# Expert rows added to x1 in DRAM by the stores themselves, with a new order of slots over partitions

## What was changed

The stores of an item's rows no longer write to ys: they add to xs, which holds x1, by an indirect DMA with an add. Since both rows of a token now go to one place, each store waits for the store before it. The weights of the router are applied when ScalarE copies the result to ey, by a factor for each slot (slot_w) that TensorE places by one-hot products as it places the row numbers. An unfilled slot's row number lies past the bound and its row is left out, as before. At the end only the sum is loaded back from xs, and the sums of the two rows on VectorE are gone.

The slots of an item lay over its 64 partitions in steps of eight (slot 0 on partition 0, slot 1 on partition 8); now they lie in steps of four within each 32 (slot 1 on partition 4, slot 8 on partition 1, slot 32 on partition 32).

Besides this, w_hi and w_lo change places in memory so that one half of the third expert buffer can be loaded one pair of products earlier; the first item's up product starts on the first half of its rows; the two products that served only to keep TensorE running (WARM_ROWS) are gone; gfin is loaded earlier and by another queue; a table load of ScalarE is asked for ahead of the end.

```diff
-        w_hi = [at(f"w_hi{s}", [P, 2, K, P], F32R, R0 + 16 * KB + 8 * KB * s) for s in range(2)]
-        w_lo = [at(f"w_lo{s}", [P, 2, K, P], F32R, R0 + 32 * KB + 8 * KB * s) for s in range(2)]
+        w_hi = [at(f"w_hi{s}", [P, 2, K, P], F32R, R0 + 16 * KB + 16 * KB * s) for s in range(2)]
+        w_lo = [at(f"w_lo{s}", [P, 2, K, P], F32R, R0 + 24 * KB + 16 * KB * s) for s in range(2)]
...
-        ys = nc.dram_tensor("ys", [2 * T, D], F32, kind="Internal").ap()
-        ys_halves = ys.rearrange("r (j f) -> (r j) f", j=2)
+        xs_halves = xs.rearrange("r (j f) -> (r j) f", j=2)
...
+            sp.wait_ge(S["mm_done"], 2 * PEND - 2)
+            load13(2, 2, 0)
             sp.wait_ge(S["x1_ready"], K // 2)
             store_x(0)
             sp.wait_ge(S["mm_done"], 2 * PEND)
-            load13(2, 2)
+            load13(2, 2, 1)
...
-            sp.dma_start(x_back[:, :, :], xs.rearrange("(t p) d -> p t d", p=P)).then_inc(S["x_back_ld"], 16)
+            sp.dma_start(gfin_sb[:, :], gfin.partition_broadcast(P)).then_inc(S["gfin_ld"], 16)
...
-                sp.dma_start(got[0][t][:, :], ys[t * P:(t + 1) * P, :]).then_inc(gathered[t], 16)
+                sp.dma_start(x_back[:, t, :], xs[t * P:(t + 1) * P, :]).then_inc(gathered[t], 16)
...
-                tile(mm[s][1], s, 1, m_hi, m_lo)
                 if q:
                     for m in (2 * q - 2, 2 * q - 1):
                         logits(m)
                         to_tokens(m)
+                tile(mm[s][1], s, 1, m_hi, m_lo)
...
-                last = nc.tensor.matmul(st[1][:, 0:RUNS], is_q[:, a, :], is_item[:, a, :],
+                last = nc.tensor.matmul(st[1][:, 0:RUNS], is_q[:, a, :], is_x[:, a, :],
...
-            for _ in range(WARM_ROWS):
-                nc.tensor.matmul(mm[0][1][:, :], ident, cst[:, 0:T], start=True, stop=True)
+            pe.wait_ge(S["found_ready"], 2)
+            for s in range(2):
+                at_s = slice(s * SLOTS, (s + 1) * SLOTS)
+                for a in range(2 * TT):
+                    for j in range(2):
+                        last = nc.tensor.matmul(mm[0][1][j * SLOTS:(j + 1) * SLOTS, s * RUNS:(s + 1) * RUNS],
+                                                is_q[:, a, at_s], is_w[:, a, :],
+                                                start=(a == 0), stop=(a == 2 * TT - 1))
+            last.then_inc(S["rows_ps"], 1)
...
+                    if first and k % 4 == 0:
+                        pe.wait_ge(S["first_rows"], k // 4 + 1)
...
-            pe.wait_ge(S["xgT_ready"], 1)
-            up_item(0, 0, None)
+            pe.wait_ge(w13_ld[0][0], FIRST)
+            up(0, 0, None, FIRST, True)
...
-                A(ey[s][:, :], mm[s][1][:, :], ACT.Copy).then_inc(S["y_copied"], 1)
+                A(ey[s][:, :], mm[s][1][:, :], ACT.Copy, scale=slot_w[:, s, ds(i, 1)]).then_inc(S["y_copied"], 1)
...
-            act.wait_ge(S["all_stored"], 1)
+            copy_y(n + 1, 1, stored, last_pair)
+
+            A(small[:, 3:4], eps_ln, ACT.Sqrt)
             for t in range(TT):
-                act.dma_start(got[1][t][:, :], ys[T + t * P:T + (t + 1) * P, :]).then_inc(gathered[t], 16)
-            for t in range(TT):
-                act.wait_ge(S["both_added"], t + 1)
+                act.wait_ge(gathered[t], 16)
...
-            def store(i, s):
+            def store(i, s, before):
+
 
                 n = 2 * i + s
+                pool.wait_ge(*before)
                 pool.wait_ge(S["y_rows"], n + 1)
                 pool.wait_ge(S["y_copied"], n + 1)
                 pool.sem_inc(S["y_store"], 1)
                 nc.gpsimd.indirect_dma_start(
-                    ys_halves, bass.IndirectOffsetOnAxis(ap=item_rows[s][:, :], axis=0), ey[s][:, :], None,
-                    bounds_check=4 * T - 1, oob_is_err=False).then_inc(y_st[s], 16)
+                    xs_halves, bass.IndirectOffsetOnAxis(ap=item_rows[s][:, :], axis=0), ey[s][:, :], None,
+                    bounds_check=2 * T - 1, oob_is_err=False, compute_op=ALU.add).then_inc(y_st[s], 16)
...
-            store(0, 0)
-            store(0, 1)
+            store(0, 0, (S["x_stored"], 32 * TT))
+            store(0, 1, (y_st[0], 16))
             with pool.Fori(1, pairs) as i:
                 store_rows(i, 0, 16 * i)
                 store_rows(i, 1, 16 * i)
                 fetch_pair(i + 2)
-                store(i, 0)
-                store(i, 1)
+                store(i, 0, (y_st[1], 16 * i))
+                store(i, 1, (y_st[0], 16 * i + 16))
...
-            for part, s in ((slice(0, SLOTS), 0), (slice(SLOTS, P), 1)):
-                TS(to_128[:, part].rearrange("p (a b) -> p a b", b=8),
-                   cst[:, C_Q:C_Q + SLOTS].rearrange("p (b a) -> p a b", b=8), float(s * SLOTS), None, ALU.add)\
-                    .then_inc(S["preset_done"], 1)
...
+            for s in range(2):
+                for h in range(0, SLOTS, 32):
+                    TS(to_128[:, s * SLOTS + h:s * SLOTS + h + 32].rearrange("p (e i) -> p e i", i=4),
+                       cst[:, C_Q + h:C_Q + h + 32].rearrange("p (i e) -> p e i", i=4), float(s * SLOTS), None, ALU.add)\
+                        .then_inc(S["preset_done"], 1)
+            dve.wait_ge(S["preset_done"], 8)
...
-            step(TTo(filled[:, :], st[1][:, 0:RUNS], slot_of[:, :], ALU.add))
-
-            step(TS(past[:, :], filled[:, :], float(T), -float(T), ALU.is_ge, ALU.mult))
-            step(TTo(row_x[:, :], past[:, :], filled[:, :], ALU.add))
+            step(TS(row_x[:, :], st[1][:, 0:RUNS], float(T), None, ALU.add))
...
+            step(TTo(is_w[:, :, :], is_item[:, :, :],
+                     over(wgts[:, :, :].rearrange("p k t -> p (k t)"), [P, 8, RUNS], 2), ALU.mult))
...
-            step(STT(row_y[:, :, :].rearrange("p s i -> p (s i)"), mm[1][1][:, 0:2 * RUNS], 2.0,
-                     half_of[:, :, :].rearrange("p s i -> p (s i)"), ALU.mult, ALU.add))
+            for j in range(2):
+                part = slice(j * SLOTS, (j + 1) * SLOTS)
+                step(TS(row_y[part, :, :].rearrange("p s i -> p (s i)"), mm[1][1][part, 0:2 * RUNS],
+                        2.0, float(2 * T + j), ALU.mult, ALU.add))
...
+            dve.wait_ge(S["rows_ps"], 3)
+            step(V.tensor_copy(slot_w[:, :, :].rearrange("p s i -> p (s i)"), mm[0][1][:, 0:2 * RUNS]))
+            dve.sem_inc(S["rows_ready"], 1)
             dve.wait_ge(S["rows_stored"], 16 * TT)
-            rows(0)
+            for half, there in ((0, S["xgT_half"]), (1, S["xgT_ps"])):
+                dve.wait_ge(there, 1)
+                k = slice(4 * half, 4 * half + 4)
+                TTo(xgT[:, k, :], tr[half][:, :, :], par[:, k, V_GF:V_GF + 1].to_broadcast([P, 4, P]), ALU.mult)\
+                    .then_inc(S["first_rows"], 1)
+            dve.wait_ge(S["first_rows"], 2)
+            dve.sem_inc(S["xgT_ready"], 1)
...
-            dve.wait_ge(S["x_back_ld"], 16)
-            for t in range(TT + 1):
-                if t < TT:
-                    dve.wait_ge(gathered[t], 32)
-                    for k in range(2):
-                        STT(x_back[:, t, :], got[k][t][:, :], wgt[k][:, t:t + 1], x_back[:, t, :], ALU.mult, ALU.add)\
-                            .then_inc(S["both_added"] if k else S["first_added"], 1)
-                        if k == 0:
-                            dve.wait_ge(S["first_added"], t + 1)
-                if t:
-                    dve.wait_ge(S["final_root"], t)
-                    V.reciprocal(rstd[:, t - 1:t], rstd[:, t - 1:t]).then_inc(S["final_inv"], 1)
-                    dve.wait_ge(S["final_inv"], t)
-                    STT(x_back[:, t - 1, :], x_back[:, t - 1, :], rstd[:, t - 1:t], gfin_sb[:, :], ALU.mult, ALU.mult)\
-                        .then_inc(S["fin_ready"], 1)
+            for t in range(TT):
+                dve.wait_ge(S["final_root"], t + 1)
+                V.reciprocal(rstd[:, t:t + 1], rstd[:, t:t + 1]).then_inc(S["final_inv"], 1)
+                dve.wait_ge(S["final_inv"], t + 1)
+                STT(x_back[:, t, :], x_back[:, t, :], rstd[:, t:t + 1], gfin_sb[:, :], ALU.mult, ALU.mult)\
+                    .then_inc(S["fin_ready"], 1)
```

More of the change, by code:

```diff
@@ L53 @@
 WARM = 4
-WARM_ROWS = 2
 CREDIT = 2
@@ L150, in build @@
         o = [R6 + 6 * KB]
-        kept_from = R7 - 1472
+        kept_from = R7 - 1632
         def small_tile(name, shape, dt=F32):
@@ L183, in build @@
         eidx = [small_tile(f"eidx{k}", [P, TT]) for k in range(2)]
-        wgt = [kept_tile(f"wgt{k}", [P, TT]) for k in range(2)]
+        wgts = small_tile("wgts", [P, 2, TT])
+        wgt = [wgts[:, k, :] for k in range(2)]
         ehots = small_tile("ehots", [P, 2, TT, E])
@@ L195, in build @@
         pq = small_tile("pq", [P, 2, TT])
-        value = small_tile("value", [P, 2, TT])
-        filled = small_tile("filled", [P, RUNS])
-        past = small_tile("past", [P, RUNS])
+        is_x = small_tile("is_x", [P, 2 * TT, RUNS])
+        is_w = small_tile("is_w", [P, 2 * TT, RUNS])
```

(113 more changed lines are left out.)

## The program it belongs to

```python
x = x + mixer_block(x, ...)                     # x1 below
h = rms_norm(x, norm_ffn)
# router: best of 4 groups, then the best 2 of its 8 experts, weights top_w
y[t] = sum over the 2 experts e of t: top_w * ((silu(h @ w1[e]) * (h @ w3[e])) @ w2[e])
x = x + y
out = rms_norm(x, norm_final)
```

## Where the time went without the edit

| what | value |
|---|---|
| time, median of 3 runs | 1185.64 us (1185.52 to 1188.31) |
| profiled execution, its own time | 1187.78 us |
| its span in the trace | 1186.0 us |
| TensorE matmul, busy | 1094.6 us (92%) |
| VectorE, busy | 450.1 us (38%) |
| ScalarE, busy | 287.6 us (24%) |
| GpSimd, busy | 409.6 us (35%) |
| DMA, moved in all | 287.99 MB, mean 243 GB/s |
| chain that ended last | TensorE 74%, DMA 16%, issue 3%, GpSimd 3%, VectorE 2% |

### Profiler output for the unedited kernel

One profiled execution on the slowest core, in us unless ns is written; L12 is line 12 of the kernel. 1 busy time (PEld: TensorE's weight loads), 2 busy tenths in 40 slices (PEclk: granted clock), 3 DMA queues, 4 the chain that ended last, 5 costly groups with the idle time before them and its releaser, 6 DMA issues.

```text
span 1186.0 us, 14613 instructions
## 1 busy us (share of the span) xinstructions
PE 1094.6 (92%) x4914; PEld 682.9 (58%) x4915; DVE 450.1 (38%) x703; ACT 287.6 (24%) x366; POOL 409.6 (35%) x382
## 2 busy tenths in 40 slices
PE   7999999999999999999999579997999997798890
PEld 5888888888788888888886323332333332232230
DVE  5999999544365235522212611100010110011005
ACT  6323332213454234423221301110111110010012
POOL 5454576456684355464451001110111111111110
PEclk8999999999999999999999679998999998899995
DMA  6223212221332233323347959999999999999966
GB/s 229 92 86 107 106 72 106 106 103 74 107 112 101 71 142 107 106 80 106 106 197 334 385 223 425 426 425 428 426 429 424 427 427 428 427 428 426 413 262 234
DMA packets 34879, 287.99 MB, mean 243 GB/s; under 512 B 6736, under 2 KB 6880, under 8 KB 15776
## 3 DMA queue, kind: packets, MB, share of 16 engines
q1 hardware_dynamic: 27824, 273.13, 56.9%
q0 software_dynamic: 6448, 12.36, 2.8%
q10 hardware_dynamic: 576, 2.10, 0.5%
HBM read 283.36 MB, written 15.73 MB: 252 GB/s over the span
## 4 chain that ended last, share of the span: by engine, by line
PE 74%; DMA 16%; issue 3%; POOL 3%; DVE 2%; ACT 1%; SPq 0%; POOLq 0%; DVEq 0%; ACTq 0%
PE mm L396 15%; PE mm L395 15%; PE mm L397 15%; PE mm L610 15%; DMA ew<-in_w 14%; PE mm L622 9%; POOL w_lo L922 2%; PE tr L595 1%; POOL sqv_sum L964 1%; DMA xg<-hs,row_x 1%; PE st L602 1%; PE st L521 1%; DVE x_back L1480 1%; DMA xt<-in_xT 1%; DMA got<-ys 1%
## 5 line engine op out<-in xcount | busy, mean ns | idle before, releaser
L922 POOL TENSOR_TENSOR w_lo<-w_raw,w_hi 128x512 fp32r<-128x512 f32 x216 | 281.9, 1336 | 240.6 <-ACT w_hi L686 240.6
L610 PE MATMUL mm<-ew,xgT 128*64 128x512 f32 x1152 | 263.6, 600 | 4.8 <-issue 4.6
L395 PE MATMUL mm<-h_hi,w_hi 128*128 128x512 f32 x576 | 225.5, 392 | 0.0
L396 PE MATMUL mm<-h_lo,w_hi 128*128 128x512 f32 x576 | 224.4, 390 | 0.0
L397 PE MATMUL mm<-h_hi,w_lo 128*128 128x512 f32 x576 | 224.4, 390 | 0.0
L622 PE MATMUL mm<-ew,eactT 128*64 128x512 f32 x576 | 143.8, 646 | 30.4 <-DMA ew<-in_w 29.5
L610 PEld LDWEIGHTS mm<-ew,xgT 128*64 128x64 f32 x1152 | 79.8, 138 | 159.0 <-issue 158.9
L1468 DVE TENSOR_TENSOR eup<-mm,esig 128x256 f32<-128x256 f32 x36 | 15.3, 425 | 402.7 <-ACT esig L871 402.7
L1156 DVE SCALAR_TENSOR_TENSOR tr<-zb_pad,par,tr 128x512 f32<-128x512 f32 x232 | 154.8, 755 | 0.0
L686 ACT ACTIVATE w_hi<-w_raw 128x2048 fp32r<-128x2048 f32 x54 | 103.2, 1911 | 112.3 <-PE mm L397 109.3
L395 PEld LDWEIGHTS mm<-h_hi,w_hi 128*128 128x128 f32 x576 | 108.2, 188 | 23.5 <-issue 0.7
(11 more groups left out here) (265 smaller groups left out, 1181.6 us busy)
## 6 DMA issues: line engine op xcount, KB each, us to landing
ew<-in_w SPq DMA_DIRECT2D x94, 2048.0 KB, 29.4
w_raw<-in_stream SPq DMA_DIRECT2D x54, 1024.0 KB, 4.8
ew<-in_w SPq DMA_DIRECT2D x8, 512.0 KB, 11.4
w_raw<-in_stream SPq DMA_DIRECT2D x4, 512.0 KB, 8.6
xt<-in_xT SPq DMA_DIRECT2D x4, 512.0 KB, 8.2
x1T<-in_xT POOLq DMA_DIRECT2D x1, 2048.0 KB, 10.4
xs<-x_tok SPq DMA_DIRECT2D x8, 256.0 KB, 6.0
hs<-h SPq DMA_DIRECT2D x4, 512.0 KB, 9.0
```

The source lines that it names most:

```text
L395: nc.tensor.matmul(acc[:, :], w_hi[s][:, j, k, :], hi[:, k, :], start=(k == 0), stop=False)
L396: nc.tensor.matmul(acc[:, :], w_hi[s][:, j, k, :], lo[:, k, :], start=False, stop=False)
L610: last = nc.tensor.matmul(mm[s][0][j * SLOTS:(j + 1) * SLOTS, :], xgT[:, k, s * SLOTS:(s + 1) * SLOTS], ew13[w][k // 4][:, k % 4, j, :], s ...
L922: last = TTo(w_lo[s][:, :, at_k, :], w_raw[s][:, :, at_k, :], w_hi[s][:, :, at_k, :].bitcast(F32), ALU.subtract)
```

## On the chip

New time over old: 1.0122, so slower.

The kernel after takes 1201.38 us (median of 4 runs, 1196.31 to 1204.9) against 1186.09 us before (1185.52 to 1188.31). The ratio is 1.0122, 95% interval 1.0088 to 1.0155: slower by some 15 us, and outside the forecast range. The profiled execution after took 1204.9 us, the longest of the four, with a span of 1203.1 us; before, 1187.78 us with 1186.0 us.

What follows compares the result with a forecast made beforehand. While the experts run, the stream of their weights was taken to bound the kernel. Gains of 6 us ahead and 9 us behind, less 6 us for the adds' reading, made 9 us off: 1176 us, between 1166 and 1188.

Steps and rivals of the forecast that it cites:

- The start: Ahead of the stream of weights: 4 us off the first gather and 2 us of small steps, together 6 us off.
- 4 us of the first gather: Before the experts: earlier loading takes some 5 us of traffic from the crowd around the 9.34 us gather; 4 us off.
- 2 us of small steps: Before the first product: 1.78 us of issue, half the first scaling and two small VectorE steps go; 2 us off.
- The half of the third expert's weights: Ahead of the stream: 2 MB asked for one pair of products earlier, about 14 us, in a slice moving 334 GB/s.
- The end: Behind the stream: result rows no longer come back; 10 us off, less 1 us for the last store: 9 us.
- The load of the sums: Behind the stream: half of the 6.31 us wait for the loads may go.
- The stream of weights sets the pace between: While experts run: weights bound the kernel at 424 to 430 GB/s from about 710 us; gains count only ahead or behind.
- The adds' reading: Inside the full stream: adding reads about 4 MB of x1, up to 10 us at 427 GB/s; 6 us on.
- Each store waits for the one before: At the end only: the last store must add and wait for the one before, within a 1 us cost.
- the 1 us for the last store: At the end: the last store, 2.60 us before, must now add and wait for the one before; 1 us on.
- The strongest way to the other side: Stores: layout crowds slots onto fewer engines while stores also read; weights 25 us or more later, about 1197 us; slower 0.14.

## Looking back

### Why the prediction was wrong

The forecast was a gain of 9 us, to 1176 us in a range of 1166 to 1188; measured were 1201.38 us, a loss of 15 us. The main cause is the meeting of two parts of the change: stores that add land late (11.5 us after their issue in the median, 8.4 us for stores that write), and each waits for the one before. Without the waits, with first and second choices added into rows of their own, the adds took 1174.43 us; with them 1201.38 us. Stores that write instead of adding, which leaves the sums out, took 1163.48 us with the waits and 1163.74 us without.

Point by point:

- **The start, forecast 6 us off: 4 us of the first gather, 2 us of small steps.** The sum was about right, its parts less so: the first product came at 688.86 us instead of 694.34 us, 5.5 us sooner. The first gather took 6.69 us instead of 9.34 us, a gain of 2.7 us; some 3 us came from the issue time and the small steps before the product. The half of the third expert's weights was asked for 11 us sooner (640.83 instead of 651.80 us), where 14 us were counted on. No run took any of the edits at the start away alone.
- **The end, forecast 9 us off.** Right, and a little small: from the last copy of a result to the end it was 19.5 us instead of 29.7 us, 10.2 us less. The last store, which adds, landed in 3.72 us where the writing one took 2.60 us, as counted. The load of the sums, of which half was to go, stayed at 5.92 us instead of 6.31 us; the work behind it shrank from 19.4 to 7.8 us.
- **The stream of weights sets the pace between.** For the kernel before this holds: the traffic stood at 424 to 429 GB/s (the prediction read 430). Its chain, though, was not only in short pieces on TensorE between waits: the four long waits for weights are 160 us of the 462 us from the first product to the last copy, and nearly all the rest is TensorE. In the kernel after it no longer held, because of the waits in turn, below.
- **The adds' reading, forecast 6 us on, at most 10 us.** A cost of the adds to the stream was rightly expected, its size low: with no store waiting for another, adds took 10.7 us more than writes. It was priced as 4 MB more of traffic. The runs show it in the transfer engines' time instead: a packet that adds 2 KB took 176 ns, while written rows took about 80 ns per 2 KB. The count of bytes read was the same with adds and with writes.
- **Each store waits for the one before, priced only as a part of the 1 us for the last store.** This is the step that failed. The prediction left the waits out of the middle, where it took the weights to set the pace, and did not compare the pace that the weights left with what two stores in turn need. Before, a pair of items took 25.6 us in the mean of all 18. Two writes in turn, with GpSimd's gather between pairs, fit into that: 23.4 us in a pair that didn't wait for weights. Two adds in turn don't: most pairs took 28 to 31 us, as one of 29.9 us with 14.86 and 11.32 us for the stores and the rest for GpSimd's issue. The mean rose to 27.5 us a pair. From the first product to the last copy the kernel went from 462.0 to 494.8 us, and its chain ran mostly through the stores where it had run through TensorE and waits for weights. 27.0 us of the time measured are this.
- **The strongest way to the other side, 1197 us: the layout crowds the filled slots onto fewer transfer engines and the weights land later.** The time came out near it, but not by that way, so the nearness is luck. The weights landed sooner (16.6 us after they were asked for in the median, 29.4 us before), and the layout was a gain: with adds in turn the old one took 1210.23 us against 1201.38 us, with plain stores 1170.07 us against 1163.48 us.

One way through the runs, in medians: from 1186.09 us the ends and the other small edits take it to 1170.07 us (plain stores in turn, old layout), the new layout to 1163.48 us, adds without turns to 1174.43 us, and the turns to 1201.38 us.

The turns could not simply have been left out. The Trainium skill, "DMA: Bandwidth & Descriptors", section "Rules for kernel authors", says that an accumulating DMA reads its destination and writes it later, that another write landing in between is lost, and that one has to wait for the earlier DMA's semaphore. No run here let two adds meet on one row; the run without turns gave first and second choices rows of their own.

### What to carry to other kernels

A chain of operations that must go one after the other has a pace of its own, however far off the critical path each of them is: add up the landing times under load of one round, with the issuing engine's part, and compare that with the mean pace of the stage before a wait is put in. Here 15 + 11 + 4 us for a pair of adds stood against 25.6 us. The landing times of the writes before (8.4 us in the median) were in the profile already and left only a few us of room for two in turn; what an add takes under load was not, and only a run showed it. A DMA that adds is to be priced in the engines' time too, which a figure of bytes moved doesn't show: 11.85 MB took 3.9% after the change, where 12.36 MB had taken 2.8% before.

### What the runs showed of the hardware that was not expected

- The indirect store that adds kept GpSimd busy for 1574 ns each, one that writes for 1000 ns, over 36 of either.
- A 2 KB packet that adds took about twice as long as one that writes (medians of 176 and 85 ns), and most of the written rows went in packets of 4 KB, at 159 ns. The Trainium skill, "DMA: Bandwidth & Descriptors", section "SDMA does more than copy", places the add in small compute units inline with the data stream. The trace of this case shows that the add was not free for the engine: 4.3% of the 16 engines' time for the queue with adds, 3.2% with writes, for the same bytes.
- Where in an item's 64 partitions the filled rows lie moved the time by 6.6 us with writes and 8.9 us with adds, for the same bytes.
- The kernel whose stores set the pace varied more: 1196.31 to 1204.9 us over 4 runs, against 1163.2 to 1164.48 us for the same kernel with plain stores.
